# Two-layer pair of blocks: merges moved one stage behind their branches, first modulation tiles in one run, suffix sums as products of two halves

## What was changed

It has three parts. (1) `up_b` goes behind `r_v`, and `up_c` behind `b_kq`: the last steps of the state space branch run beside `r_v`, those of retention beside `b_v`, and the last heads of stick breaking beside `up_c`. The retention output gets buffers of its own (`YRh`, `YRl`), and several buffers move. (2) `one_plus` and the rest of that softplus go behind all 16 modulation tiles on VectorE, and behind the root of the first norm on ScalarE. (3) The suffix sums were three float32 products a head (432, 144 and 32 columns), and the triangle and ones matrices float32 too. Now ScalarE rounds the summand to fp32r (`SSh`), VectorE makes the rest (`SSl`), and each half is multiplied in fp32r, six products a head. ScalarE's copy comes right behind VectorE's mask; VectorE's subtraction comes at the end of its head.

```diff
@@ -138,10 +138,11 @@
                Phase(f"dt{l}", "dt", 1, l=l), Phase(f"s_x{l}", "conv_silu", 8, l=l),
                Phase(f"s_bc{l}", "conv_silu", 8, l=l, t0=8), Phase(f"s_z{l}", "act", 8, l=l, **tail),
                Phase(f"r_q{l}", "rotate", 8, l=l, **tail), Phase(f"r_k{l}", "rotate", 8, l=l),
-               Phase(f"up_b{l}", "merge", 16, "HB", l=l, **tail),
-               Phase(f"r_v{l}", "vtok", 8, l=l), Phase(f"r_g{l}", "act", 8, l=l, **tail),
-               Phase(f"up_c{l}", "merge", 16, "HY", l=l, **tail),
+
+               Phase(f"r_v{l}", "vtok", 8, l=l), Phase(f"up_b{l}", "merge", 16, "HB", l=l, **tail),
+               Phase(f"r_g{l}", "act", 8, l=l, **tail),
                Phase(f"b_v{l}", "vtok", 8, l=l), Phase(f"b_kq{l}", "act", 16, l=l),
+               Phase(f"up_c{l}", "merge", 16, "HR", l=l, **tail),
                Phase(f"up_d{l}", "merge_split", 16, "HY", l=l, **tail),
...
@@ -298,13 +300,18 @@
         AB = tiles("acs_rows", [P, 8, TOK], 24)
         SD = tiles("s_dt", [16, 7, TOK], 6.4)
 
-        RSQ, RRT = tiles("r_squares", [P, 8, TOK], 43.2), tiles("r_roots", [P, 4, TOK], 39.2)
+        RSQ, RRT = tiles("r_squares", [P, 8, TOK], 16), tiles("r_roots", [P, 4, TOK], 24)
 
         RQ, RK = tiles("r_q", [P, 8 * TOK], 51.3), tiles("r_k", [P, 8 * TOK], 59.3)
-        RV, RG, RP = tiles("r_v", [P, 3, D], 16), tiles("r_g", [P, 8, TOK], 28), tiles("r_p", [P, 2, PACK], 36)
-
-        BK, BV, BQ = tiles("b_k", [P, 8 * TOK], 16), tiles("b_v", [P, 3, D], 28), tiles("b_q", [P, 8 * TOK], 40)
-        ZS, SA, SS, SW = (tiles(n, [P, 2, PACK], 48 + 4 * i) for i, n in enumerate(("b_z", "b_a", "b_s", "b_w")))
+        RV, RG, RP = tiles("r_v", [P, 3, D], 40), tiles("r_g", [P, 8, TOK], 0), tiles("r_p", [P, 2, PACK], 8)
+
+        YRh, YRl = tiles("yr_hi", [P, DT8, TOK], 32, F32R), place("yr_lo", [P, DT8, TOK], F32R, at=s8_at)
+
+        BK, BV, BQ = tiles("b_k", [P, 8 * TOK], 16), tiles("b_v", [P, 3, D], 40), tiles("b_q", [P, 8 * TOK], 24)
+        ZS, SA, SS, SW = (tiles(n, [P, 2, PACK], 51.5 + 3.25 * i) for i, n in enumerate(("b_z", "b_a", "b_s", "b_w")))
+
+        SSh, SSl = tiles("b_s_hi", [P, 2, PACK], 64.5, F32R), tiles("b_s_lo", [P, 2, PACK], 51.5 + 3.25 * 2, F32R)
+        ONESR, SUFR = tiles("ones_exact", [P, P], 67.75, F32R), tiles("suffix_exact", [P, P], 68.25, F32R)
...
@@ -566,6 +573,12 @@
                 else:
                     pe.wait_ge(bank_free[s], p.use[t] + 1)
                 pe.wait_ge(sig["copied"], p.base["copied"] + t + 1)
+                if p.name.startswith("r_v") and t < 2:
+
+                    pe.wait_ge(side["y_taken"], 8 * p.l + 7 + t)
+                if p.name.startswith("b_v") and t < 2:
+
+                    pe.wait_ge(side["y_rstd"], 8 * p.l + 5 + t)
                 keys = KEYS if p.T == TOK else KEYS[:2]
                 for i, (q, n) in enumerate(keys):
                     last = pe.transpose(b[0:n, i * P:(i + 1) * P], CO[:, s, q:q + n], ident)
@@ -710,8 +723,8 @@
                 run(f"s_z{l}", beside=lambda c: front(c - 3) if c >= 3 else None)
                 run(f"r_q{l}", beside=lambda c: head(c))
                 run(f"r_k{l}", beside=lambda c: head(8 + c))
-                run(f"up_b{l}", (side["side_lo"], 8 + 24 * l),
-                    beside=lambda t: head(16 + t // 2) if t in (0, 2, 4) else None)
+                run(f"r_v{l}", beside=lambda c: head(16 + c) if c <= 2 else None)
+                run(f"up_b{l}", (side["side_lo"], 8 + 24 * l))
 
             def retention(l):
                 pe.wait_ge(sig["mixed"], by[f"r_k{l}"].end["mixed"])
@@ -735,8 +748,8 @@
                 def sum_head(h):
                     pe.wait_ge(side["y_sq"], 8 * l + 4 + h + 1)
                     if h >= 2:
-                        pe.wait_ge(side["y_rstd"], 8 * l + 4 + h - 1)
-                    pe.matmul(B[h % 2][:, 0:TOK], ONES[:, :], RSQ[:, 2 * h, :], start=True, stop=True).then_inc(side["y_sum"], 1)
+                        pe.wait_ge(side["ret_copy"], 8 * l + h + 5)
+                    pe.matmul(B[h][:, 0:TOK], ONES[:, :], RSQ[:, 2 * h, :], start=True, stop=True).then_inc(side["y_sum"], 1)
 
                 def beside(c):
                     if c in (0, 2, 4, 5):
@@ -748,7 +761,7 @@
                         sum_head(1)
 
                 run(f"r_g{l}", beside=beside)
-                run(f"up_c{l}", (side["side_lo"], 16 + 24 * l), beside=lambda t: sum_head(2 + t // 2) if t in (0, 2) else None)
+                run(f"b_v{l}", beside=lambda c: sum_head(2 + c) if c < 2 else None)
 
             def stick_breaking(l):
                 p = by[f"b_kq{l}"]
@@ -766,14 +779,16 @@
                     pe.wait_ge(side["sb_sp"], 8 * l + h + 1)
                     if h:
                         pe.wait_ge(side["sb_logw"], 8 * l + h)
-                    S = SS[:, h % 2]
                     b = B[2]
-
-                    pe.matmul(b[:, 0:PACK], suffix, S[:, 0:PACK], start=True, stop=False)
-                    pe.matmul(b[:, P:272], ONES[:, :], S[:, 272:416], start=False, stop=False)
                     both = b[:, P:416].rearrange("p (a n) -> p a n", a=2)[:, :, P:]
-                    pe.matmul(both, ONES[:, :], S[:, 416:432].unsqueeze(1).to_broadcast([P, 2, 16]), start=False, stop=True)\
-                        .then_inc(side["sb_r"], 1)
+
+
+                    for i, S in enumerate((SSh[:, h % 2], SSl[:, h % 2])):
+                        pe.matmul(b[:, 0:PACK], SUFR[:, :], S[:, 0:PACK], start=i == 0, stop=False)
+                        pe.matmul(b[:, P:272], ONESR[:, :], S[:, 272:416], start=False, stop=False)
+                        last = pe.matmul(both, ONESR[:, :], S[:, 416:432].unsqueeze(1).to_broadcast([P, 2, 16]), start=False,
+                                         stop=i == 1)
+                    last.then_inc(side["sb_r"], 1)
 
                 def outputs(h):
                     pe.wait_ge(side["sb_w"], 8 * l + h + 1)
@@ -790,7 +805,8 @@
                         outputs(i - 2)
 
                 run(p.name, beside=lambda c: head(c // 2 - 1) if c >= 2 and c % 2 == 0 else None)
-                run(f"up_d{l}", (side["side_lo"], 24 + 24 * l), beside=lambda t: head(7 + t // 2) if t in (0, 2, 4) else None)
+                run(f"up_c{l}", (side["side_lo"], 16 + 24 * l), beside=lambda t: head(7 + t // 2) if t in (0, 2, 4) else None)
+                run(f"up_d{l}", (side["side_lo"], 24 + 24 * l))
 
             def run(name, ready=None, beside=None, inside=None):
                 p = by[name]
@@ -864,9 +880,7 @@
                 run(f"s_x{l}")
                 run(f"s_bc{l}")
                 state_space(l)
-                run(f"r_v{l}")
                 retention(l)
-                run(f"b_v{l}")
                 stick_breaking(l)
                 run(f"mix_out{l}", lows(f"up_d{l}"))
...
@@ -1230,8 +1246,7 @@
                 log_exp()
                 run(f"r_q{l}", beside=lambda c: head(c))
                 run(f"r_k{l}", beside=lambda c: head(8 + c))
-                for i in range(16, 21):
-                    head(i)
+                run(f"r_v{l}", beside=lambda c: head(16 + c) if c <= 4 else None)
 
             def halves(before, hi, t):
                 for k in (t, t + 1):
@@ -1247,12 +1262,20 @@
 
                 run(f"r_g{l}", beside=lambda c: take((2, 4, 5, 6).index(c)) if c in (2, 4, 5, 6) else None)
                 log_exp()
-                for h in range(4):
-                    inverse_root(B[h % 2][:, 0:TOK], RRT[:, h, :], 1.0 / 256, side["y_sum"], 8 * l + 4 + h + 1, side["y_rstd"])
-                    halves(16 * l + 8, Yh, 2 * h)
+
+                def behind(c):
+                    if c < 4:
+                        inverse_root(B[c][:, 0:TOK], RRT[:, c, :], 1.0 / 256, side["y_sum"], 8 * l + 4 + c + 1, side["y_rstd"])
+                    if 1 <= c <= 4:
+                        halves(16 * l + 8, YRh, 2 * c - 2)
+
+                run(f"b_v{l}", beside=behind)
 
             def stick_breaking(l):
                 log_exp()
+                if l == 0:
+                    act.copy(ONESR[:, :], ONES[:, :])
+                    act.copy(SUFR[:, :], suffix)
 
                 def soft(h):
                     b, n8 = h % 2, 8 * l + h
@@ -1268,6 +1291,8 @@
                 def head(i):
                     if i < 8:
                         soft(i)
+                        act.wait_ge(side["sb_strict"], 8 * l + i + 1)
+                        act.copy(SSh[:, i % 2, :], SS[:, i % 2, :]).then_inc(side["sb_high"], 1)
                     if 1 <= i <= 8:
                         act.wait_ge(side["sb_logw"], 8 * l + i)
                         act.activation(SW[:, (i - 1) % 2, :], SW[:, (i - 1) % 2, :], ACT.Exp).then_inc(side["sb_we"], 1)
@@ -1285,8 +1310,6 @@
             for h in range(8):
                 act.wait_ge(side["bias_sum"], h + 1)
                 act.copy(RW[:, h, 0:SEQ], B[1 + h % 3][:, 0:SEQ]).then_inc(side["bias_row"], 1)
-            act.wait_ge(const_ready, 2)
```

(75 more changed lines are left out.)

## The computation

```python
def hybrid_layer(...):                       # second block, called for two layers
    h = rmsnorm_2(h_res, n_mix_pre)
    proj = jnp.einsum('bld,de->ble', h, w_in)
    ...
    y_a = short_conv_mixer(a_b, a_c, a_x, conv_a, valid)
    y_b = ssd_mixer(s_z, s_xbc, s_dt, ...)
    y_c = retention_mixer(r_q, r_k, r_v, r_g, valid)
    y_d = stick_breaking_mixer(sb_q, sb_k, sb_v, valid)
    branches = jnp.stack([y_a, y_b, y_c, y_d], axis=2)
    up = jnp.einsum('blnw,nwd->blnd', branches, w_branch)
    gates = jax.nn.sigmoid(gate_logits.reshape(b, L, N_BRANCH, D_MODEL))
    merged = jnp.sum(gates * up, axis=2)
    ...
def stick_breaking_mixer(q, k, v, valid):
    ...
    z = jnp.einsum('bthd,bshd->bhts', q_blk, kh) * scale
    l_neg = jnp.where(m, jax.nn.log_sigmoid(-z), 0.0)
    log_w = jax.nn.log_sigmoid(z) + lax.cumsum(l_neg, axis=3, reverse=True) - l_neg   # the suffix sums
    w = jnp.where(m, jnp.exp(log_w), 0.0)
    return jnp.einsum('bhts,bshe->bthe', w, vh)
def first_block(x, c, ...):
    cs = jax.nn.silu(c)
    mod = cs @ mod_w[l] + mod_b[l]           # shift and scale of the first projection
    ...
```

## The kernel as it stood

| | |
|---|---|
| time before, median of 3 | 2278.27 us (2276.96 to 2279.3) |
| the profiled execution, its own time / span | 2274.23 us / 2272.4 us |
| granted TensorE clock, mean | 0.996 |
| TensorE busy | 2206.9 us (97%) |
| VectorE busy | 1541.7 us (68%) |
| ScalarE busy | 1168.2 us (51%) |
| DMA | 428.18 MB, mean 188 GB/s; 368 GB/s in the first fortieth of the span |
| chain that ended last | TensorE 86%, VectorE 7%, ScalarE 4%, DMA 2% |
| first product of `lru_x` starts | 33.24 us |

### Its profile

The page is one execution under the profiler, slowest core; times in us unless marked ns, Lnnn a source line. Parts: engine busy times, 40 slices in busy tenths (PEclk is TensorE's granted clock), DMA queues, the critical chain, the costliest instruction groups (busy, mean ns, idle before and its releaser), DMA issues.

```text
span 2272.4 us, 40774 instructions
## 1 busy us (share of the span) xinstructions
PE 2206.9 (97%) x17052; PEld 2142.5 (94%) x17052; DVE 1541.7 (68%) x2543; ACT 1168.2 (51%) x1930; POOL 20.4 (1%) x27
## 2 busy tenths in 40 slices
PE   7999999899999999999999999999999999999998
PEld 5889998899999999999999999999999999999998
DVE  6858995775568688665555765586878655567663
ACT  3635444554444567445455644444766454656443
POOL 0000000000000000000000100000000000001000
PEclk9999999999999999999999999999999999999999
DMA  9859995356655555444534555556654535354653
GB/s 368 323 175 350 368 391 197 135 191 224 191 174 168 180 184 160 150 139 149 150 111 151 164 175 162 164 172 186 195 170 149 165 121 174 121 155 154 186 177 118
DMA packets 123189, 428.18 MB, mean 188 GB/s; under 512 B 14528, under 2 KB 18816, under 8 KB 122368
## 3 DMA queue, kind: packets, MB, share of 16 engines
q1 hardware_dynamic: 123008, 425.58, 57.7%
HBM read 422.87 MB, written 2.66 MB: 187 GB/s over the span
## 4 chain that ended last, share of the span: by engine, by line
PE 86%; DVE 7%; ACT 4%; DMA 2%; issue 1%; SPq 0%; POOL 0%; DVEq 0%; ACTq 0%
PE stream L495 25%; PE stream L497 25%; PE stream L496 25%; PE stream L501 6%; DVE w_lo L396 2%; DMA raw<-in_ffn_up 2%; PE side L635 2%; PE side L642 1%; DVE mod_raw L1372 1%; ACT w_hi L888 1%; DVE mod_raw_first L1372 1%; PE side L694 1%; PE side L772 1%; ACT L1069 1%; PE side L571 0%
## 5 line engine op out<-in xcount | busy, mean ns | idle before, releaser
L495 PE MATMUL stream<-h_hi,w_hi 128*128 128x272 f32 (+1 forms) x3344 | 965.4, 289 | 8.7 <-DVE conv_out L1563 5.0
L497 PE MATMUL stream<-h_hi,w_lo 128*128 128x272 f32 (+1 forms) x3344 | 954.3, 285 | 0.0
L496 PE MATMUL stream<-h_lo,w_hi 128*128 128x272 f32 (+1 forms) x3344 | 951.9, 285 | 0.0
L396 DVE TENSOR_TENSOR w_lo<-raw,w_hi 128x1024 fp32r<-128x1024 f32 (+1 forms) x642 | 770.8, 1207 | 170.3 <-ACT w_hi L888 168.0
L888 ACT CAST w_hi<-raw 128x1024 fp32r<-128x1024 f32 (+1 forms) x642 | 655.4, 1037 | 262.9 <-DMA raw<-in_ffn_down 90.2
L495 PEld LDWEIGHTS stream<-h_hi,w_hi 128*128 128x128 f32 x3344 | 630.4, 189 | 15.6 <-issue 7.1
L497 PEld LDWEIGHTS stream<-h_hi,w_lo 128*128 128x128 f32 x3344 | 630.6, 189 | 0.0
L496 PEld LDWEIGHTS stream<-h_lo,w_hi 128*128 128x128 f32 x3344 | 629.5, 188 | 0.6
L495 PE MATMUL stream<-f_hi,w_hi 128*128 128x256 f32 (+1 forms) x704 | 199.0, 283 | 0.0
L497 PE MATMUL stream<-f_hi,w_lo 128*128 128x256 f32 (+1 forms) x704 | 198.6, 282 | 0.0
L496 PE MATMUL stream<-f_lo,w_hi 128*128 128x256 f32 (+1 forms) x704 | 198.1, 281 | 0.0
(11 more groups left out here) (320 smaller groups left out, 2843.0 us busy)
## 6 DMA issues: line engine op xcount, KB each, us to landing
raw<-in_ffn_up SPq DMA_DIRECT2D x176, 512.0 KB, 4.3
mod_raw<-in_mod_w SPq DMA_DIRECT2D x96, 512.0 KB, 5.2
raw<-in_ffn_down SPq DMA_DIRECT2D x64, 512.0 KB, 4.3
raw<-in_a_cx SPq DMA_DIRECT2D x32, 512.0 KB, 3.7
raw<-in_up_a SPq DMA_DIRECT2D x32, 512.0 KB, 3.5
raw<-in_up_b SPq DMA_DIRECT2D x32, 512.0 KB, 3.5
raw<-in_up_c SPq DMA_DIRECT2D x32, 512.0 KB, 3.5
raw<-in_b_kq SPq DMA_DIRECT2D x32, 512.0 KB, 3.5
```

What stands on the lines that cost most here:

```text
L396: eng.tensor_tensor(w_lo[:, x.slot, 0:x.kb * P], raw[:, x.slot, 0:x.kb * P], w_hi[:, x.slot, 0:x.kb * P].bitcast(F32), ALU.subtract).then_ ...
L495: pe.matmul(ps, w_hi[:, x.slot, W], rhs[0][:, k, off:off + n], start=first, stop=False)
L496: pe.matmul(ps, w_hi[:, x.slot, W], rhs[1][:, k, off:off + n], start=False, stop=False)
L497: return pe.matmul(ps, w_lo[:, x.slot, W], rhs[0][:, k, off:off + n], start=False, stop=last)
```

## Forecast, written ahead of the run

TensorE, busy 97% of the span, was taken to bound the kernel. Suffix sums 9.0, merges 9 and start 1.5, less 3 for low-half waits, gave 16.5 us: from 2278.3 to 2262 us, between 2256 and 2270.

## Timing with the edit

New time over old: 0.997, so close to no change.

The changed kernel takes 2269.15 us, the median of six runs (2266.32 to 2274.59), against 2277.55 us of the kernel before on the same chip. The ratio is 0.997, with a 95% interval of 0.9961 to 0.998: 0.3% faster, some 7 us by the ratio and 8.4 us by the medians, where 16.5 us (0.7%) were forecast. The time lies inside the stated range of 2256 to 2270 us, at its slow end. The profiled execution took 2274.59 us of its own with a span of 2272.7 us. That is the slowest of the six, so the two spans (2272.4 before, 2272.7 after) must not be subtracted.

The account below looks back on a forecast made before the run.

Parts of the forecast that it names:

- Merges: TensorE's six merges: with up_b and up_c a stage behind, their waits for ScalarE's sigmoid vanish; 9 us taken off.
- Suffix sums: Suffix sums of each head: fp32r halves at the stream's rate save 0.56 us a head, 9.0 us over 16 heads.
- The caution in the step: Suffix sums: no profile row shows fp32r products this narrow, so the saving was given as 4 to 10 us.
- The lower bound that was given: Suffix sums: the saving was put at 4 to 10 us, so at least 4.
- The low half: Head 7 in up_c: TensorE waits some 1.5 us for VectorE's late low half, 3 us over both layers.
- The start: Kernel start: softplus behind the modulation tiles moves the first product from 33.24 to about 31.8 us, a gain of 1.5 us.

## Review

### Why the prediction had the direction right and the size wrong

The kernel went from 2277.55 to 2269.15 us, ratio 0.997 (0.9961 to 0.998), where 2262 us was forecast from 2278.3: 16.5 us faster, against 8.4 by the medians and 7 by the ratio. The main cause of the gain is the moved merges: alone they made the kernel 4.9 us faster (2271.02 against 2275.94 us, 0.9973), while the suffix sums alone and the start alone each gave 0.9997, nothing clear of the noise. The main cause of the shortfall is a new wait that the sum had at nothing: TensorE stands 5.1 us for squares that VectorE makes late. Next come the products of the suffix sums, sized at 9.0 us and worth 5.6, and the start, taken at 1.5 us and worth nothing that shows. A second new wait, 3.5 us for the low half of the suffix sums, was forecast at 3. With only the order of work changed so that both waits, 8.6 us in all, nearly go, the same kernel took 2259.71 us, 0.9921 of before. That this lies near the 2262 us is luck: other terms add up to it.

**Merges.** The step said that with up_b and up_c one stage behind their branches the waits for the sigmoid vanish, 9 us. That part was right: the merges' share of them fell from 10.5 to 1.2 us, 9.3 less. The step that failed is that nothing was charged for where the branch's last steps went: behind them TensorE now waits 5.1 us, in r_v. Before, VectorE did those steps in one run while TensorE multiplied the gates of up_b, and it had time to spare. VectorE's timeline of the kernel before at that place (in brackets the idle time before, and what ended it):

```profile
915.50 0.79 DVE L1361 TENSOR_TENSOR yb_lo<-scratch,yb_hi 128x272 fp32r<-128x272 f32 x2
916.21 0.49 DVE L1785 SCALAR_TENSOR_TENSOR scratch<-s_xs,params,side 128x272 f32<-128x272 f32 x1
...
918.19 0.44 DVE L1795 TENSOR_TENSOR s_squares<-s_squares 128x272 f32<-128x272 f32 x1 [0.73 <-ACT s_squares L1220]
921.91 0.92 DVE L1801 SCALAR_TENSOR_TENSOR scratch<-scratch,params,s_roots 128x272 f32<-128x272 f32 x2 [3.28 <-ACT s_roots L1093]
```

The same steps after, now beside r_v:

```profile
919.99 2.35 DVE L403 TENSOR_TENSOR w_lo<-raw,w_hi 128x1024 fp32r<-128x1024 f32 x2
922.50 0.91 DVE L1854 MEMSET r_v<- 128x1024 f32 x1 [0.16 <-issue]
923.45 0.79 DVE L1384 TENSOR_TENSOR yb_lo<-scratch,yb_hi 128x272 fp32r<-128x272 f32 x2
924.16 1.22 DVE L403 TENSOR_TENSOR w_lo<-raw,w_hi 128x1024 fp32r<-128x1024 f32 x1
...
925.82 0.47 DVE L1808 SCALAR_TENSOR_TENSOR scratch<-s_xs,params,side 128x272 f32<-128x272 f32 x1
...
927.78 0.44 DVE L1818 TENSOR_TENSOR s_squares<-s_squares 128x272 f32<-128x272 f32 x1 [0.72 <-ACT s_squares L1236]
```

The low halves of the weights, the clearing of the value buffer (0.91 us) and the copies of the values now stand in between, and VectorE hardly rests. TensorE reaches this place 5.5 us later in this profile than before (its first scores start at 853.89 instead of 848.37), but the squares come 4.1 us later than that alone would make them (927.78 less 918.19 less 5.5). TensorE asks for them behind the third tile and stands. TensorE's own timeline after, in layer 0:

```profile
928.28 0.73 PE L715 MATMUL side<-s_squares,ones 128*128 128x272 f32 x2 [2.07 <-DVE s_squares L1818]
```

In layer 1 the same wait is 2.87 us. With the product issued one tile later and nothing else changed, the wait fell from 5.1 to 0.2 us, 1.2 us came back at the transposes, and the kernel took 2264.38 us (0.995 of before).

**Suffix sums.** The step said 0.56 us less a head, 9.0 over 16 heads, from the stream's 0.46 ns a column. The mechanism was right and the size off: a head takes 0.86 us against 1.21, 0.35 less, 5.6 in all. The caution in the step went to the narrow products, and these cost about what was estimated; it is the wide ones that were mis-sized. Each of the two products of 432 columns takes about 0.29 us and not 0.20, which is 0.18 of the 0.21 us missing. The lower bound that was given, 4 us, did hold. With the split alone the kernel took 2275.43 us against 2275.94.

**The low half.** The step forecast that TensorE would wait some 1.5 us at the last head of each layer, where heads are one tile apart, 3 us in all, and not between the others. This was right: 3.5 us in two waits, none at the other heads. The order on VectorE made it, as the trace after shows: mask, difference, minimum, a gap of 0.63 us for the exponential, weights, output, and only then the low half.

```profile
1138.70 0.38 DVE L1927 TENSOR_SCALAR b_w<-b_w 128x432 f32<-128x432 f32 x1
1139.72 0.61 DVE L1929 TENSOR_TENSOR b_w<-b_w,consts 128x432 f32<-128x432 f32 x1 [0.63 <-ACT b_w L1298]
1140.24 0.43 DVE L1384 TENSOR_TENSOR y_lo<-side,y_hi 128x272 fp32r<-128x272 f32 x1
1140.59 0.60 DVE L1384 TENSOR_TENSOR b_s_lo<-b_s,b_s_hi 128x432 fp32r<-128x432 f32 x1
```

With the low half made in that gap the wait fell to 0.3 us and the kernel took 2264.77 us (0.9952 of before). With the split alone on the kernel before, these 3.5 us took back most of the 5.6.

**The clock behind a wait.** This was not in the sum. In the profiled run of the kernel after, three of the four new waits, those of 2.07, 2.87 and 1.9 us, were followed by a stretch at a lower granted clock; the fourth, of 1.7 us, was not. The windows (busy times of PE, PEld, DVE, ACT and POOL, then PEclk as a share of full speed, DMA share and GB/s):

```profile
928.00:934.00 6.00, 5.72 (x33) 5.56 (x33) 5.02 (x7) 1.07 (x3) 0.00 (x0) 0.72 0.18 71
1744.00:1750.00 6.00, 5.68 (x33) 5.51 (x33) 5.06 (x7) 1.06 (x3) 0.00 (x0) 0.72 0.04 17
1952.00:1958.00 6.00, 5.45 (x29) 5.20 (x30) 2.44 (x5) 0.95 (x2) 0.00 (x0) 0.72 0.23 80
```

At 0.72 each of these windows loses 1.7 us of full clock (6 us by 0.28), 5.1 in all. Behind the last wait the products of 256 columns start 0.21 us apart up to 1956.76 and 0.12 apart from 1956.97 on, so 0.72 is a mean of two levels, the lower about half the upper. The Trainium skill's page "TensorE: Matmul & The Clock Gate", section "Part 1: The HAM clock gate", names two states of the gate, half rate at 1.2 GHz and full rate at 2.4 GHz; the two distances agree with them. The kernel before lost nearly as much behind waits that have gone: its waits for the sigmoid of 2.63 us in layer 0 and 2.22 in layer 1 were each followed by a stretch that cost 1.7 us, its wait of 2.82 us by none. In the kernel without both new waits the clock stood at 1.00 from the first scores to 2248 us.

**The start.** The step said that the first product moves from 33.24 to 31.8 us and that these 1.5 us count. The first half held (30.75 in the kernel after, 31.65 with the start alone), the second did not show: both kernels reach the first feed-forward phase at 144.0 to 144.3 us, as the kernel before does (144.12). In the kernel after, transfers and modulation tiles stand in the chain of waits between 85 and 121 us, and TensorE idles 1.9 us between 34 and 145 us, where it did not idle before. Alone, the start gave 0.9997 (0.9985 to 1.0009).

**The sum again.** From the first state space scores to the end: 9.3 us less of waits in the merges and 5.6 less of products, 5.1 and 3.5 more of waits, so 6.3 less. The clock takes 0.9 back: counted in windows of 2 us, the missing share of the granted clock adds up to 6.7 us before and 7.7 after, the last microseconds of the span included. That makes 5.4 less; measured 5.2. The medians say 8.4 us and the ratio's interval 4.5 to 9, so the traced 5.2 lie inside it. What the medians show above that is not traced to a part of the change: the first 850 us varied between 848.4 and 854.1 us over the profiles, and the slow stretches come in some executions and not in others.

### What to carry to other kernels

Moving a stage away from a place where one engine waits moves its steps onto the other engines' next stretch; read what those engines have to do there, and when the first engine asks for the result, before counting the removed wait as gained. On an in-order engine look for the gap in which it waits for another engine: the low half cost 3.5 us at the end of its head and 0.3 in a gap that was there already. Time gained in front of a stretch that transfers hold is likely to be waited for again inside it.

### What was unexpected of the hardware

A product of 432 fp32r columns in this sequence took 0.28 to 0.30 us, 0.67 ns a column, while the stream's 272 columns take 0.125 us, 0.46 ns a column; what makes the difference was not tried. The same wait for the squares in layer 1, 2.9 us, was followed by a slow stretch that cost 1.7 us in the profile of the kernel after, and by none in that of the kernel with the low half moved, whose windows from 1730 to 1756 us stayed at 1.00. With the merges moved alone a wait of 2.8 us there was followed by 3.4 us lost. Nor did the length of the wait decide it: in the kernel with the product for the squares issued later, a wait of 1.67 us was followed by a stretch that cost 1.7 us. So the price of such a wait differs by up to 3 us from run to run, and two profiles are compared better with the clock's share taken out.
